# A new schedule for a hybrid encoder layer: FFN1 tiles that run into each other, mixer input kept in DRAM, attention woven between the branch gates, and scores on array halves

## The edit

FFN1: the next tile's input is normalised and transposed during this tile's up and down work, and the mixer's transposes, keys and values of a tile are placed between the gate and up groups of the next one. The mixer's input of the own tiles is stored to DRAM (`hms`) and loaded again later. The memory projections and the load of the down weights come after the first weights. Keys and queries are projected once (before also a second time with permuted columns) with tokens on partitions, rotated there and transposed. PSUM is handed out by single banks. The square roots of most norms become a Newton iteration on VectorE. In the own tiles, 132 steps (128 of attention, 4 of memory) are woven with 48 pieces of four gate matmuls; a step's scores use 64 contraction rows each, and values and ones have 64 columns each. The exponential is taken in two instructions of 512 columns, over three score banks. The 24 branch projections, the output projection and FFN2 come after the woven stage. Of the projections, the vector work and the stores, only parts are shown.

```diff
...
-            for t in range(NA):
-                for b in range(4):
-                    transposes(t, b)
-                ffn(t, t, ("x1", t))
-                e.wait_ge(s["hT"], T.at("hT", ("x1", t), 3))
-                loaded("kkv", t)
-                w = weights(("kkv", t), 8)
-                p = free("kk", t)
-                for a in range(2):
-                    for k in range(8):
-                        i = e.matmul(p[:, a, :], lhsT=w[:, k, a * 128:(a + 1) * 128], rhs=hT[:, k, :],
-                                     start=(k == 0), stop=(k == 7))
-                i.then_inc(s["kk"], T.up("kk", t))
-                sumsq("k", t)
-                p = free("vv", t)
-                for b in range(4):
-                    for k in range(8):
-                        i = e.matmul(p[:, 0, b * 128:(b + 1) * 128], lhsT=hT[:, k, b * 128:(b + 1) * 128],
-                                     rhs=w[:, k, 256:384], start=(k == 0), stop=(k == 7))
-                i.then_inc(s["vv"], T.up("vv", t))
...
-                for hp in range(4):
-                    e.wait_ge(s["qb"], T.at("qb", tb, hp))
-                    if tb == 0 and hp == 0:
-                        e.wait_ge(s["vb"], T.at("vb", NA - 1))
-                    for kb in range(34):
-                        if kb < 32:
-                            p = free("qk", tb, hp, kb)
-                            e.matmul(p[:, 0, :], lhsT=KT[:, kb * 128:(kb + 1) * 128], rhs=AT[:, hp, :],
-                                     start=True, stop=True)
-                            e.matmul(p[:, 1, :], lhsT=KT[:, kb * 128:(kb + 1) * 128], rhs=vn[:, hp, :],
-                                     start=True, stop=True).then_inc(s["qk"], T.up("qk", tb, hp, kb))
-                        if kb >= 2:
-                            k2 = kb - 2
-                            i3 = (hp * 32 + k2) % 3
-                            if k2 == 0:
-                                po = free("pv", tb, hp)
-                            e.wait_ge(s["exp"], T.at("exp", tb, hp, k2))
-                            e.matmul(po[:, 0, :], lhsT=VA[:, k2, :], rhs=mx[:, i3, 0:512],
-                                     start=(k2 == 0), stop=(k2 == 31))
-                            e.matmul(po[:, 1, :], lhsT=VB[:, k2, :], rhs=mx[:, i3, 512:1024],
-                                     start=(k2 == 0), stop=(k2 == 31)).then_inc(s["pv"], T.up("pv", tb, hp, k2))
...
+def step_of(i):
+    h, r = divmod(i, 33)
+    return (h, None) if r == 0 else (h, r - 1)
+def stage():
+    pieces = 48
+    i = 0
+    for p in range(pieces):
+        want = ((p + 1) * STEPS + pieces - 1) // pieces
+        while i < want:
+            yield "step", i
+            i += 1
+        yield "piece", p
+    while i < STEPS + LAG:
+        yield "step", i
+        i += 1
...
+    hms = nc.dram_tensor("hms", [NB, 128, 8 * TT], BF16).ap()
...
+            def gate_up(t, j, k0, k1, up, end):
+                if k0 == 0:
+                    if j % 2 == 0:
+                        loaded("wu" if up else "wg", t, j // 2)
+                    take("F", RING_F, ("u" if up else "g", t, j), end)
+                p = bank("u" if up else "g", t, j)
+                key = ("wu" if up else "wg", t, j // 2)
+                c = j % 2
+                for k in range(k0, k1):
+                    i = e.matmul(p[:, :], lhsT=weights(key, 8)[:, k, c * 128:(c + 1) * 128], rhs=hT[:, k, :],
+                                 start=(k == 0), stop=(k == 7))
+                if k1 == 8:
+                    if up:
+                        i.then_inc(s["u"], T.up("u", t, j))
+                    else:
+                        i.then_inc(s["g"], T.up("g", t, j))
...
+            def attend(tb, i):
+                if i < STEPS:
+                    h, kb = step_of(i)
+                    pa = take("S", RING_S, ("sc", tb, i, 0), ("ex", tb, i, 0))
+                    pb = take("S", RING_S, ("sc", tb, i, 1), ("ex", tb, i, 1))
...
+                        e.wait_ge(s["vv"], T.at("vv", NA - 1, 1))
+                    if kb is None:
+                        e.matmul(pa, lhsT=KmT[:, h, 0:128], rhs=QmO[:, h, :], start=True, stop=True)
+                        e.matmul(pb, lhsT=KmT[:, h, 128:256], rhs=QmO[:, h, :], start=True, stop=True
+                                 ).then_inc(s["sc"], T.up("sc", tb, i))
+                    else:
+                        e.matmul(pa, lhsT=KT[0:64, kb * 128:(kb + 1) * 128], rhs=QO[0:64, h, :],
+                                 start=True, stop=True)
+                        e.matmul(pb, lhsT=KT[64:128, kb * 128:(kb + 1) * 128], rhs=QO[64:128, h, :],
+                                 start=True, stop=True).then_inc(s["sc"], T.up("sc", tb, i))
+                if i >= LAG:
+                    j = i - LAG
+                    h, kb = step_of(j)
+                    n = (tb * STEPS + j) % NP
+                    g = 2 * h if kb is None else 2 * h + 1
+                    if not kb:
+                        take("O", [6], ("oz", tb, g), ("oz", tb, g), 2)
+                    po, pz = ps[:, 6, :], ps[:, 7, :]
+                    e.wait_ge(s["ex"], T.at("ex", tb, j, 1))
+                    if kb is None:
+                        for a in range(2):
+                            e.matmul(po, lhsT=Vm[:, a, h * 128:(h + 1) * 128], rhs=mx[:, n, a * 512:(a + 1) * 512],
+                                     start=(a == 0), stop=(a == 1))
+                        for a in range(2):
+                            i = e.matmul(pz, lhsT=ones[:, :], rhs=mx[:, n, a * 512:(a + 1) * 512],
+                                         start=(a == 0), stop=(a == 1))
+                    else:
+                        for a in range(2):
+                            e.matmul(po[a * 64:(a + 1) * 64, :], lhsT=V[:, kb, a * 64:(a + 1) * 64],
+                                     rhs=mx[:, n, a * 512:(a + 1) * 512], start=(kb == 0), stop=(kb == 31))
+                        for a in range(2):
+                            i = e.matmul(pz[a * 64:(a + 1) * 64, :], lhsT=ones[:, a * 64:(a + 1) * 64],
+                                         rhs=mx[:, n, a * 512:(a + 1) * 512], start=(kb == 0), stop=(kb == 31))
+                    i.then_inc(s["pv"], T.up("pv", tb, j))
+            def gates(tb, q, k0, k1, ring, bufs):
+                if k0 == 0:
+                    if q % 4 == 0:
+                        loaded("bg", tb, q // 4)
+                    take(ring, bufs, ("bg", tb, q), ("tg", tb, q))
+                for k in range(k0, k1):
+                    i = e.matmul(bank("bg", tb, q), lhsT=weights(("bg", tb, q // 4), 8)[:, k, (q % 4) * 128:(q % 4 + 1) * 128],
+                                 rhs=hM[:, k, :], start=(k == 0), stop=(k == 7))
+                if k1 == 8:
+                    i.then_inc(s["bg"], T.up("bg", tb, q))
...
+            for t in range(NA):
+                e.wait_ge(s["hT"], T.at("hT", ("x", t), 3))
+                for j in range(NJ):
+                    gate_up(t, j, 0, 8, False, ("silu", t, j))
+                    gate_up(t, j, 0, 8, True, ("at", t, j))
+                    if t:
+                        if 1 <= j <= 4:
+                            transposes(("x1", t - 1), j - 1, "T", [6, 7])
+                        if 3 <= j <= 6:
+                            e.wait_ge(s["hT"], T.at("hT", ("x1", t - 1), j - 3))
+                            kv(t - 1, j - 3, hM, [3, 4])
+                        if j == 12:
+                            ktr(t - 1, "K", [5])
+                    elif 10 <= j <= 11:
+                        transposes("mem", j - 10, "T", [6, 7])
+                for b in range(4):
+                    down(t, b, 0, 44)
+                    if t + 1 < NA:
+                        if b == 0:
+                            transposes(("x", t + 1), 0, "T", [6, 7])
+                        elif b == 1:
+                            transposes(("x", t + 1), 1, "T", [6, 7])
+                            transposes(("x", t + 1), 2, "T", [6, 7])
+                        elif b == 2:
+                            transposes(("x", t + 1), 3, "T", [6, 7])
...
+            for tb in range(NB):
+                project(tb)
+                for what, n in stage():
+                    if what == "step":
+                        if tb == 0 and n == 12:
+                            ktr(NA - 1, "F", RING_F)
+                        attend(tb, n)
+                    else:
+                        gates(tb, n // 2, 4 * (n % 2), 4 * (n % 2) + 4, "F", RING_F)
+                merge(tb)
+                wo(tb)
+                for b in range(4):
+                    transposes(("x2", tb), b, "T", [7])
+                e.wait_ge(s["hT"], T.at("hT", ("x2", tb), 3))
+                t = NA + tb
+                for j in range(NJ):
+                    gate_up(t, j, 0, 8, False, ("silu", t, j))
+                    gate_up(t, j, 0, 8, True, ("at", t, j))
+                for b in range(4):
+                    down(t, b, 0, 44)
...
```

(202 more changed lines are left out.)

1425 lines of the change are left out of this document (732 added, 693 removed).

## The computation

```python
D_MODEL = 1024; BATCH = 4; SEQ = 4096; D_FF = 2816
# 8 query heads and 2 KV heads of 64; gMLP width 512; 4 memory heads of 128 over 256 memory tokens
for l in range(DEPTH):                                   # DEPTH = 1
    h = rmsnorm(x, ffn1_pre[l])
    x = x + 0.5 * rmsnorm(swiglu(h, ffn1_w_gate[l], ffn1_w_up[l], ffn1_w_down[l]), ffn1_post[l])
    h = rmsnorm(x, mix_pre[l])
    z = h @ w_in[l]
    q, k, v, gu, gv, qm = jnp.split(z, splits, axis=-1)
    q = apply_axial_rope(rmsnorm(q.reshape(b, s, N_Q_HEADS, HEAD_DIM), q_norm[l]), cos, sin)
    k = apply_axial_rope(rmsnorm(k.reshape(b, s, N_KV_HEADS, HEAD_DIM), k_norm[l]), cos, sin)
    br_attn = gqa_blocks(q, k, v) @ w_proj_attn[l]       # softmax over all 4096 keys
    br_gmlp = gmlp_spatial_gate(gelu(gu), gelu(gv), ...) @ w_proj_gmlp[l]
    br_mem = memory_cross_attention(qm, km, vm) @ w_proj_mem[l]
    gates = jax.nn.sigmoid(h @ w_branch_gate[l] + b_branch_gate[l])
    merged = gates[0] * br_attn + gates[1] * br_gmlp + gates[2] * br_mem
    x = x + rmsnorm(merged @ w_out[l], mix_post[l])
    h = rmsnorm(x, ffn2_pre[l])
    x = x + 0.5 * rmsnorm(swiglu(h, ffn2_w_gate[l], ffn2_w_up[l], ffn2_w_down[l]), ffn2_post[l])
```

## Baseline

| what | value |
|---|---|
| median time (3 runs: 3220.93, 3223.7, 3529.86) | 3223.7 us |
| span of the profiled execution (slowest core, 4; all cores 3206.4 to 3223.6) | 3223.6 us |
| busy PE / PEld / DVE / ACT / POOL | 2555.1 / 1119.3 / 1053.3 / 1079.9 / 191.5 us |
| chain that ended last, by engine | PE 61%, ACT 11%, DVE 10%, issue 8%, DMA 8% |
| mean granted TensorE clock, core 4 | 0.901 |
| matmul groups of the third and the fourth FFN1 tile start at | 376.7 and 526.8 us |
| gate and up: 49 matmuls one after another on the chain | 10.74 us |
| DVE AT (glu), hT eviction, htok, reciprocal of one column: mean of one | 688, 1222, 753, 158 ns |
| ACT_TABLE_LOAD | 1283 ns |

### One profiled run, no edit

One profiled execution on the slowest core, in us unless ns is written; L12 is line 12 of the kernel. 1 busy time (PEld: TensorE's weight loads), 2 busy tenths in 40 slices (PEclk: granted clock), 3 DMA queues, 4 the chain that ended last, 5 costly groups with the idle time before them and its releaser, 6 DMA issues.

```text
span 3223.6 us, 33338 instructions; the slowest of 8 cores (3206.4 to 3223.6 us)
## 1 busy us (share of the span) xinstructions
PE 2555.1 (79%) x11603; PEld 1119.3 (35%) x11832; DVE 1053.3 (33%) x1306; ACT 1079.9 (34%) x1575; POOL 191.5 (6%) x365
## 2 busy tenths in 40 slices
PE   2979797978889795469669679869678869678878
PEld 1434343434444342223224323324223334222333
DVE  2141423233332413331431431532432532423432
ACT  1121222222121212259121359221368222377221
POOL 1101000000101010000001000000000010000010
PEclk7989898989899898789889879989889989889989
DMA  9939485765748475510458310447310556210652
GB/s 193 150 86 136 98 137 101 129 107 99 113 87 124 79 118 106 97 23 7 70 95 139 92 30 7 87 88 136 78 30 11 92 94 135 52 30 10 107 101 67
DMA packets 69777, 285.46 MB, mean 89 GB/s; under 512 B 7920, under 2 KB 8048, under 8 KB 61168
## 3 DMA queue, kind: packets, MB, share of 16 engines
q0 software_dynamic: 51120, 227.69, 43.4%
q1 hardware_dynamic: 18496, 55.62, 5.4%
HBM read 489.98 MB, written 16.78 MB: 157 GB/s over the span
## 4 chain that ended last, share of the span: by engine, by line
PE 61%; ACT 11%; DVE 10%; issue 8%; DMA 8%; another core or an unknown queue 1%; ACTq 0%; DVEq 0%; SPq 0%; POOL 0%; POOLq 0%
PE pa L804 29%; PE pb L816 14%; ACT mx L547 8%; DMA wun<-w_pr 3%; PE pa L905 2%; PE pa L959 2%; DVE hT L596 2%; PE pb L959 2%; PE pa L790 2%; DMA cs<-rope 1%; DVE mx L620 1%; PE pa L856 1%; DMA xr<-xin 1%; PE pb L927 1%; DVE tbuf L609 1%
## 5 line engine op out<-in xcount | busy, mean ns | idle before, releaser
L804 PE MATMUL pa<-hT,wun 128*128 128x512 bf16 x4129 | 933.3, 387 | 30.7 <-DVE hT L596 23.8
L804 PEld LDWEIGHTS pa<-hT,wun 128*128 128x128 bf16 x4224 | 419.2, 99 | 542.1 <-issue 62.8
L816 PE MATMUL pb<-wd,AT 128*128 128x512 bf16 x2075 | 457.8, 379 | 23.1 <-DVE AT L604 21.1
L604 DVE TENSOR_TENSOR AT<-sg,pa 128x512 bf16<-128x512 f32 x264 | 181.6, 688 | 784.2 <-ACT sg L474 784.2
L474 ACT ACTIVATE sg<-pa 128x512 f32<-128x512 f32 x264 | 157.6, 597 | 704.6 <-PE pa L804 701.6
L547 ACT ACTIVATE mx<-pa 128x1024 bf16<-128x1024 f32 x352 | 369.0, 1183 | 20.4 <-PE pa L919 20.3
L816 PEld LDWEIGHTS pb<-wd,AT 128*128 128x128 bf16 x2112 | 204.8, 98 | 268.0 <-issue 26.7
L790 PE MATMUL pa<-ident,htok 128*128 128x128 bf16 x784 | 79.0, 261 | 265.5 <-DVE htok L590 151.9
L927 PE MATMUL pb<-mx,VA 128*128 128x512 bf16 x492 | 188.7, 384 | 21.9 <-ACT mx L547 21.9
L929 PE MATMUL pb<-mx,VB 128*128 128x512 bf16 x512 | 196.4, 384 | 2.0
L446 ACT ACTIVATE junk<-pb 128x1024 bf16<-128x1024 f32 x64 | 65.5, 1023 | 374.2 <-PE pb L816 293.6
(11 more groups left out here) (123 smaller groups left out, 2240.0 us busy)
## 6 DMA issues: line engine op xcount, KB each, us to landing
wun<-wg POOLq DMA_DIRECT2D x132, 512.0 KB, 7.1
wun<-wu POOLq DMA_DIRECT2D x132, 512.0 KB, 9.7
wun<-w_bg POOLq DMA_DIRECT2D x24, 1024.0 KB, 9.2
xr<-xin SPq DMA_DIRECT2D x32, 512.0 KB, 3.7
wun<-w_pr POOLq DMA_DIRECT2D x24, 512.0 KB, 11.1
wd<-wd POOLq DMA_DIRECT2D x4, 2816.0 KB, 40.9
wun<-w_kkv POOLq DMA_DIRECT2D x8, 1024.0 KB, 10.6
x1s<-xr SPq DMA_DIRECT2D x16, 512.0 KB, 2.8
```

The lines of the kernel that those rows point to most:

```text
L604: e.tensor_tensor(out=AT[:, j, :], in0=sg[j % 2][:, :], in1=p[:, 1, :], op=ALU.mult).then_inc(s["at"], T.up("at", t, j))
L804: i = e.matmul(p[:, a, :], lhsT=weights(key, 8)[:, k, c * 128:(c + 1) * 128], rhs=hT[:, k, :], start=(k == 0), stop=(k == 7))
L816: i = e.matmul(p[:, a, :], lhsT=AT[:, j, b * 128:(b + 1) * 128], rhs=wd[:, j, a * 512:(a + 1) * 512], start=(j == 0), stop=(j == NJ - 1))
```

## A guess before measuring

TensorE was taken to bound the kernel inside the FFNs, with waits between them; savings of 187 (start and FFN1), 75 (way in), 115 (three projections) and 90 us (attention) sum to 467, giving 2757, rounded to 2760 us, range 2640 to 2900.

## Timing with the edit

The kernel now needs 8.3% less time.

The kernel takes 2958.7 us (median; 2957.5 to 2960.1), the one before 3220.9, 3223.7 and 3250.2 us: a ratio of 0.917, with a 95% interval of 0.913 to 0.921. It is faster, by about 265 us from span to span, where 467 us were forecast, and it lies above the range. In some executions the cores of one die show a lower granted clock and take longer; times and ratios here leave such executions, or the cores of such a die, out.

What follows compares the result with a forecast made beforehand.

Steps and rivals of the forecast that it cites:

- woven attention stage: Own tiles: 132 steps with gates side by side at perhaps 1.3 us, 175 us; with merge, 90 us less over four tiles.
- merge behind the stage: Own tiles, after the woven attention steps: the merge was put at 28 us.
- halves of the array run side by side: Attention steps: half-array matmuls overlap, so a step is 3 full matmuls plus 1.5 of gates, about 1.0 us.
- FFN1 tiles: Seven tiles after tile 0: each from 150.1 to about 125 us, 175 less, minus 30 for the last tile's tail.
- Newton chain: FFN1 tiles: stalls behind each chain of some 2.5 us, estimated from 158 ns per small instruction.
- The start: Up to the second FFN1 tile: some 42 us less, tile 0 beginning near 22 us, its weights sharing the DMA.
- The way into the own tiles: Way in and first projection from 145 to 70 us, 75 less; three later projections together 115 less.
- the later tiles: Three projections in own tiles need not wait for FFN2: 83 to 45 us, 115 less.
- Stages of 216 us: Rival in attention: half-array matmuls run one after another, 1.64 us a step; kernel about 2910 us; no separate chance given.
- stages of 255 us with FFN1 tiles at 150 us: Strongest way to slower: halves serialise and drain, vector chains hold FFN1; about 3290 us; slower in all 0.02.

## Review

### Why the direction was right and the size wrong

The forecast was 2760 us with 2900 as its upper bound; measured were 2959 us. Point by point:

- **The woven attention stage was mis-sized, and this is the main step that failed.** It was forecast at 175 us for 132 attention and memory steps, from 1.3 us a step with the gate matmuls hidden in it. It took 213.7 us. A step without any gate work took 1.29 us already; that gates hide in it was wrong. A step's rate was set by a loop through three score banks, in which ScalarE and TensorE wait for each other. TensorE works in order, so a gate piece (four matmuls) in front of the next scores delays the next exponential as well: ScalarE then waited 0.76 us instead of 0.20. With the gates moved behind all the steps, a step still took 1.29 us and an own tile only 13 to 14 us more, of 41 us of gate work. With a fourth score bank the stage fell to 179.5 us and the kernel to 2833 us. That one bank is 125 of the 199 us between forecast and result. The merge behind the stage took 35 us where 28 were forecast. From the first attention step to the output projection an own tile takes 12 us longer than before on average (247 against 235), 48 us over four, where 90 us less were forecast. With the 125 us of the fourth bank it would be some 77 us less, as an estimate.
- **That halves of the array run side by side was right.** Both score matmuls of a step start within 0.01 us of each other, and with both put on one half the second starts 0.21 us later and the kernel took 86 us more. The Trainium skill, "TensorEngine Tiling (Array Packing)", Key Properties, says that tiles operate independently and in parallel; this trace agrees. The same section says that a change of tiling mode drains the engine. The trace fits that too: from scores to values it is 0.32 us from start to start, from values to ones, in the same mode, 0.24 us. In the kernel with four score banks a step with no wait took 0.88 us, where three pairs at 0.22 us, the step of a full matmul (352 in 77.5 us), would be 0.66. The forecast's 1.0 us for a step with its share of gates, before any drains, is 1.23 us by such times (0.88 us and 48 pieces of 0.97 us over 132 steps).
- **FFN1 tiles were mis-sized: 133 to 136 us, not 125.** The seam was removed as forecast, and with it put back (transposes, keys and values of a tile in one piece before the next tile) a tile took 144.4 us and the kernel 62 us more. So about 10 of the 16 us that a tile gained come from this seam. What was missed is that VectorE became the bound of the down projection. A Newton chain was put at 2.5 us from the 0.16 us of a small instruction; it takes 3.1 to 3.2 us, as each of its twelve instructions starts 0.26 us after the one before:

```profile
578.75 0.16 DVE L708 TENSOR_TENSOR nt<-rs 128x1 f32<-128x1 f32 x1
579.02 0.16 DVE L710 SCALAR_TENSOR_TENSOR nt<-nt,nx 128x1 f32<-128x1 f32 x1
579.28 0.16 DVE L713 SCALAR_TENSOR_TENSOR rs<-nt,rs 128x1 f32<-128x1 f32 x1
```

  Two chains and about 4.6 to 5.3 us of large instructions are 11 to 12 us for each block of 128 tokens, against 9.6 us of matmuls. The backlog then reaches the next tile's first gate groups. With one Newton round instead of three in every inverse square root on VectorE a tile took 125 to 126 us and the kernel 2898 us.
- **The start was mis-sized.** 42 us less up to the second FFN1 tile were forecast, 20.7 saved. The first gate matmul came at 37.9 us, not 22: TensorE waited 32 us for the first normalised blocks. Then the first tile's gate and up groups took 110.6 us at a DMA share of 1.00, with 24 us of waits for gate weights. Two loads of down weights (2816 KB each) run in that time, so that they share the DMA, as forecast, is likely the reason; no run moved them away.
- **The way into the own tiles came out at the size forecast.** From the last FFN1 tile to the first attention step 145 to 70 us was forecast; it went from 151.6 to 69.1. For the later tiles 83 to 45 was forecast; in the second own tile it went from 86.9 to 52.1. With the three FFN2 between them the saving is 195.5 us where 190 were forecast, the largest part of the gain. In the traces the mixer's input now comes from DRAM, so that no norm, transposes and evictions stand in front of the projections. Before, TensorE's transposes on the first way in waited 33.6 us in one piece for the rotation of the keys ("<-DVE mx"), with 43.8 us of a load of the rotation table on the chain at that place; after, the longest wait on the same way is 9.3 us. The forecast named neither this wait nor this load, so that the first way came out at its size is in part luck. How the saving divides between the stored input, that load and the single projection of the queries was not tried.
- **Left out of the sum:** the stretch from the first matmul of the output projection to FFN2 fell from 35.5 to 32.6 us on average, 12 us over four tiles. In front of it, and inside the attention row of the account, TensorE waited 9.0 to 10.8 us in each own tile of before for the output weights ("<-DMA wun<-w_out"). After, it waits 3.8 us there, for VectorE's merge, probably because gate and projection weights are fetched earlier in turn. As this wait went away inside the attention row, the steps and gates themselves lost more than the 12 us a tile of that row. None of this was undone in an experiment.
- **The forecast's rivals were summed loosely.** Stages of 216 us would give 2921 us by its own terms, not 2910, and stages of 255 us with FFN1 tiles at 150 us about 3250, not 3290. Neither came true.

The outcome in one line: the kernel is 265 us faster because waits at seams went away and the projections shrank (FFN1 tiles 86 us, the ways into the own tiles with the FFN2 between them 195, the output projections 12, the start 21), less the 48 us by which attention with its gates grew, as three score banks let ScalarE and TensorE wait for each other.

### What to carry to other kernels

Work woven into a stage of two engines is hidden only if the other engine has input in store while it runs: count the buffers between them (here score banks: two to work on, and two for the next step) before you count the work as free. When an instruction on a busy engine is replaced by a chain of small dependent ones on another, price the chain by the time from start to start and compare that engine's work per block with the matmuls of the same block. Look through the first own tile for a single late load before counting on the order of the work.

### What the runs showed of the hardware

A pair of 512-column matmuls on separate row halves, or separate column halves, takes about the time of one: both start together (within 0.01 us), and the next pair of the same form 0.24 us later, where full matmuls follow each other every 0.22 us. Going from row halves to column halves, back, or to full matmuls adds about 0.1 us each time (0.32 us from start to start; four gate matmuls and the change back 0.97 us). Dependent instructions of one column on VectorE start 0.26 us apart though each takes 0.16 us. On ScalarE two exponentials of 512 columns one after the other take 1.08 us, and six in a row 3.03 us in the kernel with four score banks, 0.51 us each.
